# A hybrid decoder layer pair on 8 cores: mixer LayerNorms moved to VectorE in two passes, with five orderings changed

**Profiler page.** One profiled execution on the slowest core, in us unless ns is written; L12 is line 12 of the kernel. 1 busy time (PEld: TensorE's weight loads), 2 busy tenths in 40 slices (PEclk: granted clock), 3 DMA queues, 4 the chain that ended last, 5 costly groups with the idle time before them and its releaser, 6 DMA issues.

```text
span 1879.5 us, 27924 instructions; the slowest of 8 cores (1859.0 to 1879.5 us)
## 1 busy us (share of the span) xinstructions
PE 1663.8 (89%) x10212; PEld 945.2 (50%) x10212; DVE 890.6 (47%) x1413; ACT 756.6 (40%) x1697; POOL 648.0 (34%) x488
## 2 busy tenths in 40 slices
PE   3888798889799999999978878888769999999994
PEld 2666566654344544544455556555434444445442
DVE  1466566674342212237766555666443412122458
ACT  2444344554233243333445546555323342423431
POOL 3255455554100010018764553445321000100265
PEclk8899899999899999999989889999889999999997
DMA  9813412265933015055720231112976230320012
GB/s 143 185 29 52 86 42 49 47 97 93 171 89 73 23 26 109 12 79 96 123 57 18 46 47 18 23 24 30 121 107 147 57 68 23 70 66 12 22 69 101
DMA packets 96610, 129.23 MB, mean 69 GB/s; under 512 B 57696, under 2 KB 62176, under 8 KB 96480
## 3 DMA queue, kind: packets, MB, share of 16 engines
q0 software_dynamic: 26816, 74.46, 24.3%
q1 hardware_dynamic: 69664, 52.99, 12.2%
HBM read 143.81 MB, written 31.33 MB: 93 GB/s over the span
## 4 chain that ended last, share of the span: by engine, by line
PE 59%; POOL 15%; issue 10%; DVE 7%; DMA 6%; ACT 3%; POOLq 0%; DVEq 0%; ACTq 0%; SPq 0%
PE ps L586 24%; PE ps L614 21%; PE ps L348 6%; PE ps L492 5%; POOL arena L1184 3%; POOL arena L1182 3%; DMA arena<-w_in 2%; POOL arena L1192 2%; POOL arena L1197 2%; POOL arena L1217 2%; DMA arena<-xb 2%; DMA xb<-arena 1%; DVE arena L902 1%; POOL arena L1203 1%; POOL arena L1208 1%
## 5 line engine op out<-in xcount | busy, mean ns | idle before, releaser
L586 PE MATMUL ps<-arena 128*128 128x512 bf16 (+1 forms) x2560 | 487.0, 351 | 32.6 <-DMA arena<-xb 27.1
L614 PE MATMUL ps<-arena 128*128 128x512 bf16 x2176 | 480.1, 380 | 0.0
L348 PE MATMUL ps<-arena 128*128 128x256 bf16 (+1 forms) x3456 | 406.3, 277 | 55.5 <-DMA arena<-w_in 35.4
L348 PEld LDWEIGHTS ps<-arena 128*128 128x128 bf16 x3456 | 333.4, 102 | 115.9 <-issue 63.3
L850 ACT ACTIVATE ps<-ps 128x512 f32<-128x512 f32 (+1 forms) x320 | 166.4, 520 | 520.9 <-PE ps L586 520.8
L586 PEld LDWEIGHTS ps<-arena 128*128 128x128 bf16 x2560 | 232.0, 99 | 282.9 <-issue 43.9
L614 PEld LDWEIGHTS ps<-arena 128*128 128x128 bf16 x2176 | 212.3, 98 | 250.3 <-issue 3.6
L1108 DVE TENSOR_TENSOR arena<-ps,arena 128x512 f32<-128x512 f32 x272 | 185.8, 689 | 251.0 <-PE ps L614 251.0
L1182 POOL TENSOR_TENSOR arena<-arena 128x1024 f32<-128x1024 f32 x65 | 158.7, 2442 | 331.6 <-DVE arena L902 331.3
L1334 POOL TENSOR_TENSOR arena<-arena 128x512 f32<-128x512 f32 x32 | 34.6, 1080 | 525.5 <-DVE arena L1091 525.5
L852 ACT ACTIVATE arena<-ps 128x512 bf16<-128x512 f32 (+1 forms) x320 | 170.6, 533 | 10.3
(11 more groups left out here) (115 smaller groups left out, 1519.4 us busy)
## 6 DMA issues: line engine op xcount, KB each, us to landing
arena<-w_ff POOLq DMA_DIRECT2D x32, 1024.0 KB, 15.1
arena<-w_in POOLq DMA_DIRECT2D x14, 1024.0 KB, 18.8
xb<-arena POOLq DMA_DIRECT2D x51, 256.0 KB, 3.1
arena<-xp SPq DMA_DIRECT2D x8, 1024.0 KB, 7.3
arena<-sh SPq DMA_DIRECT2D x32, 256.0 KB, 2.7
hs<-arena SPq DMA_DIRECT2D x32, 256.0 KB, 2.0
yp<-arena SPq DMA_DIRECT2D x16, 512.0 KB, 2.6
arena<-xpt POOLq DMA_DIRECT2D x8, 512.0 KB, 8.6
```

Of the source, the lines that this page charges most:

```text
L348: ins = e.matmul(ps_out, lhsT=w[:, dk, cols], rhs=xt[:, dk, 0:n], start=dk == 0, stop=dk == 7)
L586: ins = e.matmul(psum[b][:, 0:n], lhsT=F1[c % 4][:, dk, fc * 128:(fc + 1) * 128], rhs=xt, start=dk == 0, stop=dk == 7)
L614: ins = e.matmul(psum[b][:, 0:512], lhsT=HID[it % 2][:, ci * 4 + fk, j * 128:(j + 1) * 128], rhs=F2[c % 4][:, fk, half * 512:(half + 1) * ...
```

**Old kernel.**

| | us |
|---|---|
| median of 3 runs (lowest, highest) | 1867.9 (1867.1, 1956.2) |
| the profiled execution's own time | 1881.0 |
| its span, on the slowest core (core 1) | 1879.5 |
| spans of all 8 cores | 1859.0 to 1879.5 |
| PE busy in the span | 1663.8 (89%) |
| DVE, ACT, POOL busy | 890.6, 756.6, 648.0 |
| mixer phase of layer 0, MLP of layer 0 (about) | 18 to 428, 428 to 927 |
| mixer phase of layer 1, MLP of layer 1 (about) | 927 to 1352, 1352 to 1858 |
| mean granted TensorE clock, core 1 | 0.942 of full |

**Task.**

```python
proj = einsum('btd,dp->btp', x, w_in)            # q | f | i | g | B | C | h, 512 columns each
S_t = diag(f_t) S_{t-1} + k_t outer v_t          # mixer A: 4 heads, a 128x128 state per head
o_t = S_t^T q_t                                  # then an RMS norm per head, times onorm_g * silu(g)
yc  = B * conv3(C * h)                           # mixer B: depthwise causal width 3
x   = layer_norm(alpha*x + concat(o, yc) @ w_out, ln1_g, ln1_b)
x   = layer_norm(alpha*x + square(relu(x @ w_ff1)) @ w_ff2, ln2_g, ln2_b)

def layer_norm(x, g, b):
    xc = x - mean(x);  return xc * rsqrt(mean(xc*xc) + eps) * g + b
```

**Modification.** It does seven things. (1) The mixer's LayerNorm is finished on DVE: `whole_norm` does (x - mean)*LNG and then times rstd plus LNB, two `scalar_tensor_tensor` instructions of 128x1024, the first of which waits for the statistics alone. POOL's two passes and DVE's `centre` go; POOL only stores the tile (`store_tokens`). The last three tiles of the kernel (14, 15 and 16) get the same; tile 13 goes to POOL. (2) PE does state product 1 ahead of g(0) and g(1); `add_state` 1, `state_to_end` 1 and `state_copy` 1 move from the next step to the end of their own. (3) PE turns the keys after gate B 0, and ACT does `conv_tap` 0 ahead of `key_rows` 0, `conv_in` 1 after `key_rows` 1. (4) In the sample step gate B comes in two halves, old states 4 to 7 are used right after the scores and 8 to 15 after g(0), and their loads are issued in one go. (5) After the last step POOL issues the stores of tiles 14 and 15 ahead of four MLP weight loads instead of between them. (6) `load_x` and the transposed reload of a step's tokens wait for other events of the same step. (7) ACT's `queries` in layer 0 waits for its own `forget`.

```diff
 tensor: step
             gate_c_h(l, k, s, 0)
+            e.wait_ge(*d_win[4].at(l))
+            gate_b(l, k, s, 0)
             turn_keys(l, s, 0)
             if s != SAMPLE:
                 turn_keys(l, s, 1)
-            e.wait_ge(*d_win[4].at(l))
-            gate_b(l, k, s, 0)
...
             if s != SAMPLE:
                 scores(l, s, 1)
+            else:
+                sample_outputs(l, k, 4, 8)
...
-            if s != SAMPLE:
-                gate_b(l, k, s, 2)
-            else:
-                sample_outputs(l, k, 4, 8)
+            gate_b(l, k, s, 2)
             old("w", 1)
             if s == SAMPLE:
-                sample_outputs(l, k, 8, 12)
                 g(0)
-                sample_outputs(l, k, 12, 16)
+                sample_outputs(l, k, 8, 16)
                 sample_rest(l)
             else:
+                state_product(l, s, 1)
                 g(0)
                 g(1)
-                state_product(l, s, 1)
 scalar: queries, step
-            if l:
-                e.wait_ge(*v_f.at(l, s, p, "sc"))
+            e.wait_ge(*(v_f.at(l, s, p, "sc") if l else a_f.at(l, s, p, 1)))
...
             forget(l, k, s, 0)
-            if p1:
-                state_copy(l, prv, 1)
...
             conv_in(l, k, s, 0)
+            conv_tap(l, s, 0)
             key_rows(l, k, s, 0)
-            conv_tap(l, s, 0)
-            conv_in(l, k, s, 1)
             if both:
                 key_rows(l, k, s, 1)
+            conv_in(l, k, s, 1)
             conv_tap(l, s, 1)
...
             output_gate(l, s, 0)
+            if both:
+                state_copy(l, s, 1)
             if p1:
                 norm(l, 0, tile0 + 1)
 vector
+        def whole_norm(l, which, i):
+            k = i % 4
+            e.wait_ge(*d_ln.at(l, which))
+            e.scalar_tensor_tensor(out=R[:, i, :], in0=R[:, i, :], scalar=MV[k][:, 0:1], in1=LNG, op0=ALU.subtract,
+                                   op1=ALU.mult)._wait_ge(*v_ln.at(l, which, i, "mv")).then_inc(...)
+            e.wait_ge(*a_ln.at(l, which, i, "r"))
+            e.scalar_tensor_tensor(out=R[:, i, :], in0=R[:, i, :], scalar=RSTD[k], in1=LNB, op0=ALU.mult,
+                                   op1=ALU.add)._wait_ge(*v_ln.at(l, which, i, "g")).then_inc(...)
...
             forget(l, k, s, 0)
-            if p1:
-                add_state(l, prv, 1)
...
             if p0:
-                centre(l, 0, 2 * prv)
+                whole_norm(l, 0, 2 * prv)
...
             output_gate(l, k, s, 0)
             if p1:
-                centre(l, 0, 2 * prv + 1)
+                whole_norm(l, 0, 2 * prv + 1)
             if both:
+                add_state(l, s, 1)
                 output_gate(l, k, s, 1)
... gather: its wait for POOL's affine goes; the last tiles of the kernel
-                        if end and i - 1 == 13:
-                            affine(l, 1, i - 1)
+                    if end and i >= 14:
+                        whole_norm(l, 1, i)
 gpsimd: step
             if not both:
-                load_states(l, k, 8, 12)
+                load_states(l, k, 8, 16)
...
             if p0:
-                affine(l, 0, 2 * prv)
-            if not both:
-                load_states(l, k, 12, 16)
+                store_tokens(l, 0, 2 * prv, v_ln.at(l, 0, 2 * prv, "aff"))
...
             if p1:
-                affine(l, 0, 2 * prv + 1)
+                store_tokens(l, 0, 2 * prv + 1, v_ln.at(l, 0, 2 * prv + 1, "aff"))
+            if both:
+                state_to_end(l, s, 1)
 gpsimd: after the last step
-            affine(l, 0, 2 * prv)
+            store_tokens(l, 0, 2 * prv, v_ln.at(l, 0, 2 * prv, "aff"))
+            store_tokens(l, 0, 2 * prv + 1, v_ln.at(l, 0, 2 * prv + 1, "aff"))
             e.wait_ge(*p_w.at(l, LAST, 1, 1))
             load_f1(l, 1)
             load_f2(l, 1)
-            affine(l, 0, 2 * prv + 1)
             load_f1(l, 2)
             load_f2(l, 2)
```

More of the change, by code:

```diff
@@ L383, in gate_b @@
             free_bank(e, b)
-            last = 3 if s == SAMPLE else first + 1
+            last = first + 1
             for i, cc in enumerate(range(first, last + 1)):
@@ L995, in conv_mix @@
                 e.wait_ge(*p_w.at(l, o, shape_of(o)[0] - 1, 1))
-            first, i = (0, cc) if s == SAMPLE else (cc // 2 * 2, cc % 2)
+            first, i = cc // 2 * 2, cc % 2
             e.wait_ge(*p_b.at(l, s, first))
@@ L1102, in gather @@
                     if gi == 0:
-                        if half == 0:
-                            e.wait_ge(*g_ln.at(l, 0, i))
                         ins = e.scalar_tensor_tensor(out=Rh, in0=Rh, scalar=ALPHA, in1=y, op0=ALU.mult, op1=ALU.add)
@@ L1111, in gather @@
                     statistics(l, 1, i, v_r.at(l, "ff", gi, i, 1))
-                    if i > tile0:
+                    if i > tile0 and not (end and i - 1 >= 14):
                         centre(l, 1, i - 1)
-                        if end and i - 1 == 13:
-                            affine(l, 1, i - 1)
-            if gi == len(GROUPS) - 1:
+                    if end and i >= 14:
+                        whole_norm(l, 1, i)
+            if gi == len(GROUPS) - 1 and not (end and tile0 + ntl - 1 >= 14):
                 centre(l, 1, tile0 + ntl - 1)
-                if end and tile0 + ntl - 1 in (15, NPT):
-                    affine(l, 1, tile0 + ntl - 1)
         e.memset(psum[4][:, 0:512], 0.0)
@@ L1178, in load_f2, with store_tokens @@
             e.dma_start(out=F2[c % 4], in_=w_ff2[l, c], max_dma_last_dim=8192).then_inc(*d_f2[c % 4].next(l, c))
+        def store_tokens(l, which, i, done):
+            e.wait_ge(*done)
+            e.dma_start(out=xb[l, which][i * 128:(i + 1) * 128, :], in_=R[:, i, :]).then_inc(*d_xst[i // 2].next(l, which, i))
         def affine(l, which, i):
@@ L1231, in step @@
             keys(l, k, s, 0)
-            if p1:
-                state_to_end(l, prv, 1)
             query_exponent(l, s, 0)
@@ L1344, in gpsimd_program @@
                     for i in range(tile0, tile0 + ntl):
-                        if (l < DEPTH - 1 and u == 4) or (l == DEPTH - 1 and i in (13, 15, NPT)):
+                        if (l < DEPTH - 1 and u == 4) or (l == DEPTH - 1 and i >= 14):
                             continue
```

17 lines of the change are left out of this document (6 added, 11 removed).

**Effect.** Faster: a run takes 3.9% less time than it did.

The changed kernel takes 1799.3 us (median of four timed runs) beside 1874.9 of the kernel before in the same set: ratio 0.961, 95% interval 0.955 to 0.966. The forecast was 1774, with 1720 to 1835 as its range. In some executions, of the kernel before too, two or four neighbouring cores run stretches of the mixer at a granted clock near 0.81 and end later, so the medians here take in all executions, the ratios leave out the slowest ones, and where a reading hangs on it the other cores' spans are given.

A forecast was written before the change was run, and what follows sets the result against it. It took PE's waits in the mixer, chiefly o1 on `add_state`, and the slow clock after them as the bound. Gains of 34 + 24 + 31 + 5 = 94 took the median from 1867.9 to 1774, range 1720 to 1835.

The forecast's parts named there:

- prompt steps: Twelve mixer steps, six per layer: o1's wait, its slow clock and short waits go, w0's wait grows; 34 us gained.
- sample steps with the step behind each: Mixer's sample step and next prompt step: half of the 23.6 lost per layer regained, 24 us; bounds 0 and 47.
- from mixer to MLP: Mixer's end: earlier norms and stores bring the last transposed MLP input sooner, both PE waits go; 31 us, bounds 0 and 31.
- end of the kernel: Behind the last product DVE, alone on tiles 13 to 16, has less work; about 5 us gained, bounds 1 and 7.
- the boundary gains nothing: Rival at mixer to MLP: doubled weight traffic delays the transposed load by what the store gains; 1805 us, chance 0.11.
- Wait at o1, 49 removed: Prompt steps: PE's o1 no longer waits for `add_state` 1, ready with 0.4 to spare; 12/16 of 65.5 removed.
- w0, 39 of wait added: Prompt steps: PE's w0 waits for `key_rows` 0, delayed by the tap; 2.6 a step in layer 0, 3.9 in layer 1.
- The clock after w0, 29 added: Prompt steps: slow clock after w0's wait costs 2.0 a step in layer 0 and 2.9 in layer 1.
- o1 stays: Rival in prompt steps: new DVE passes meet POOL and take 3.10, `add_state` 1 is 3.3 late; 1847 us, chance 0.13.
- The clock stays low behind w0: Rival in mixer steps: clock stays low from w0 until w1 is done, costing 168; slower at 1942 us, chance 0.04.
- w0 doesn't wait longer: Rival in prompt steps: w0's chain shrinks by what the tap adds and ACT isn't late; 1723 us, chance 0.10.

The follow-up runs named there:

- both mends: Changed kernel with `key_rows` 0 ahead of the first conv tap on ACT and POOL's four MLP weight loads held until the last transposed load landed: 1748.1 us, ratio 0.935.

**Why the prediction came out as it did.**

The time was 25 above the forecast, within its range. Its sum of 94 hides one term that failed by 28 and one that was under-sized by 13: that the time came this near is in part luck, as the two errors pull in opposite directions. Set against the two profiled executions, 83.9 apart:

| term | predicted | traces |
|---|---|---|
| prompt steps | 34 | 47.2 |
| sample steps with the step behind each | 24 | 20.8 |
| from mixer to MLP | 31 | 2.5 |
| end of the kernel | 5 | 4.8 |
| in no term: a pause of 8.6 on core 1 of before at 1331.5 | 0 | 8.6 |

Where the traces' column is from: eight prompt steps run from w0 to w0 without the sample step and are 31.9 shorter in sum, 4.0 each. The stretches with the sample step, from w0 of step 2 to w0 of step 5, are 28.8 shorter; 8.0 of it is one plain prompt step in each, which leaves 20.8. PE's two waits for `xb` fell from 27.1 to 24.6. At the end, the last sum for which DVE waits on PE starts 31.9 before the span's end in the kernel before and 27.1 in the changed one. The 47.2 is what is left: 31.9, the 8.0, and 7.3 around each layer's first and last steps. The pause is on that core alone; without it the traces differ by 75, and the timed runs by 73 (0.039 of 1868).

**Failed: from mixer to MLP.** The prediction said that the transposed load would still take 15.04 with 4 MB beside it instead of 2. It took 34.11, and PE waited 9.1 and 15.5 for it where it had waited 9.5 and 17.6. In layer 0 the store was issued some 8 sooner after the last output projection and landed 11 sooner, and the load's 19 more took both back. This is the rival "the boundary gains nothing", which the prediction put at 0.11, for the reason it gave; the measured 1799 lies nearer to that rival's 1805 than to the forecast's 1774. Holding the weights takes the wait away (the run with both mends, 23 us); putting the store back changes nothing that can be measured.

**Under-sized: prompt steps.** Eight steps are 3.6 to 4.6 shorter, 4.0 on average; 34 over twelve steps is 2.8. On the two cores compared here (core 1 of before, core 0 of after), PE's waits in such a step fall by 2.25 (6.08 to 3.83), which is what the term's parts say, and the loss to the lower clock falls by 1.7 (3.2 to 1.5), where they say 0.6. So what was mis-sized is the clock. The term's parts:

- *Wait at o1, 49 removed.* Right in size and cause: 65.5 became 9.5, none of it in the twelve steps. The orders of the state product and `add_state` do it, as the run with the norm on POOL shows.
- *w0, 39 of wait added* (six of 2.6 and six of 3.9). Core 1 of the changed kernel, with all matmul records, has 18.1 in the six of layer 0 and 21.2 in those of layer 1, 39.3 together; layer 0 was 0.4 short per step and layer 1 0.4 long. That the tap belongs in that chain is shown by moving it: 20 less wait, some 26 us.
- *The clock after w0, 29 added.* Too much. The four steps of layer 0 lose (1 - granted clock) x length, on average 1.2, those of layer 1 1.9: 18 over twelve steps. In a good part of them the clock did not fall at all after w0, though the wait was as long (below). This 11 is most of the 13 that the term missed.
- *What was left uncounted.* "DVE's scan 0 no longer follows a POOL pass; gain not counted" holds in layer 1 only; in layer 0 the scan meets `state_to_end` 1 instead. The norm without any reordering gives 24 in all, 10 at the MLP's input and much of the rest at o1. That is not a gain to add to the 49: the reordering removes o1's wait in the prompt steps whoever does the norm.

**Sample steps.** 24 as half of what was lost there; the traces say 21. Undoing the reordering of the sample step costs 12 to 14 of it, and undoing the norm makes the same stretches 10 longer, so both have a part; how they add up is not shown. That 24 is so close is luck as much as working: the half was a choice between 0 and 47.

**The other rivals.** "o1 stays" did not happen: the passes took 1.25 to 1.30 in the mixer, not 3.10. Its margin was as thin as stated (0.3), and two of the three runs that took away w0's wait brought 25 and 30 of o1's wait back. "The clock stays low behind w0" did not happen: the steps run at 0.94 to 1.00. "w0 doesn't wait longer" did not either.

**What to carry to other kernels.**

When a wait goes away, list what the same engine's next wait was hidden behind it, and price it by its chain of hand-overs: that was the best part of this prediction, and in three of the experiments the wait moved on to the next link. A transfer that is late because it shares the DMA engines is not helped by sending the transfer before it sooner; hold back the bulk traffic that has slack until it has landed. And an engine's long passes off the critical path can slow another engine's passes on it: taking them away gave something in every prompt step, before any order was changed. A pass that is moved can collide anew at its new place, so ask what runs there.

**What was not expected of the hardware.**

After w0's waits the clock fell in some steps and not in others, with the same product in front and behind and waits of the same length. Four windows of the changed kernel, each from w0's start (the third number from the end is the granted clock), with the waits ahead of them 2.96, 3.39, 3.23 and 3.77:

```profile
246.96:252.00 5.04, 5.04 (x16) 1.83 (x15) 2.85 (x7) 1.19 (x6) 0.00 (x0) 0.66 0.00 0
289.47:294.00 4.53, 4.53 (x16) 1.76 (x15) 2.79 (x6) 1.02 (x5) 0.00 (x0) 0.75 0.00 0
331.26:336.00 4.74, 4.74 (x25) 2.38 (x24) 3.56 (x9) 1.19 (x6) 0.00 (x0) 1.00 0.02 5
372.47:378.00 5.53, 5.53 (x32) 2.96 (x32) 4.62 (x10) 1.19 (x6) 0.00 (x0) 1.00 0.87 170
```

0.66 and 0.75 mean that part of the stretch ran at the lower of the two levels (1.2 GHz); 1.00 means that none did. Eight of the twelve prompt waits were followed by a fall, four were not, and the longest of the four, 3.77, is longer than six of the eight. With both mends, on the slowest core, waits of 1.81 to 2.08 were never followed by a fall, and of those of 2.5 to 3.05 some were. So a wait's length alone does not decide here; what does stays open.
